# VectorE runs three pieces ahead instead of five in the narrow expert blocks

### What is the reference?

```python
def moe_swiglu(xn, router_w, wg, wu, wd):
    ...
    def expert_block(args):
        xb, e = args
        return (jax.nn.silu(xb @ wg[e]) * (xb @ wu[e])) @ wd[e]

    y_rows = lax.map(expert_block, (x_rows, block_expert)).reshape(n_rows, D)
    y = jnp.zeros((N, D), xn.dtype).at[row_token].add(y_rows * row_gate[:, None].astype(xn.dtype))
    return y.reshape(B, S, D)
```

### What was edited?

In narrow blocks each of VectorE's small operations now stands behind two pieces fewer. At the end of a narrow block the last unit's `hidden_lo` stands ahead of the next block's pieces 0 and 1 instead of behind them. ScalarE's and TensorE's orders and all of the work stay as they were.

```diff
@@ def expert_block(b, n, narrow, follows, first=False):  (VectorE)
             at = AHEAD
+            lead = AHEAD - 2 if narrow else AHEAD
             nb = narrow_place(b)
             for s, (g, up, units) in enumerate(GROUPS):
                 pieces = 2 * units
                 if first and s == 2:
                     seat_all()
-                expert_los(b, at, min(g + pieces + AHEAD, EP), narrow)
-                at = min(g + pieces + AHEAD, EP)
+                expert_los(b, at, min(g + pieces + lead, EP), narrow)
+                at = min(g + pieces + lead, EP)
                 if s:
                     hidden_lo(b, 2 * s - 2, narrow)
...
-                expert_los(b, at, min(up + units + AHEAD, EP), narrow)
-                at = min(up + units + AHEAD, EP)
+                expert_los(b, at, min(up + units + lead, EP), narrow)
+                at = min(up + units + lead, EP)
                 if s:
                     hidden_lo(b, 2 * s - 1, narrow)
...
-                past = min(up + pieces + (1 if narrow else 0) + AHEAD, EP)
+                past = min(up + pieces + (1 if narrow else 0) + lead, EP)
                 expert_los(b, at, past, narrow)
                 at = past
...
             expert_los(b, at, EP, narrow)
+            early = EARLY - 2 if narrow else EARLY
             if follows is not None:
-                expert_los(later(b), 0, EARLY, follows == "narrow")
+                expert_los(later(b), 0, early, follows == "narrow")
             hidden_lo(b, EU - 1, narrow)
             if follows is not None:
                 gathered_lo(later(b), follows == "narrow")
-                expert_los(later(b), EARLY, AHEAD, follows == "narrow")
+                expert_los(later(b), early, AHEAD, follows == "narrow")
```

### What does the profiler show before the change?

The page is one execution under the profiler, slowest core; times in us unless marked ns, Lnnn a source line. Parts: engine busy times, 40 slices in busy tenths (PEclk is TensorE's granted clock), DMA queues, the critical chain, the costliest instruction groups (busy, mean ns, idle before and its releaser), DMA issues.

```text
span 1292.2 us, 16364 instructions
## 1 busy us (share of the span) xinstructions
PE 1247.1 (97%) x6366; PEld 1021.3 (79%) x6370; DVE 1089.1 (84%) x979; ACT 881.0 (68%) x777; POOL 53.7 (4%) x54
## 2 busy tenths in 40 slices
PE   7999999999999999998999999899999989999995
PEld 6989999987887887676888767688876778887764
DVE  6786555577859999999998999998899999889995
ACT  5354444454457678897777889777788977778883
POOL 0000000000000000011000002100000210000000
PEclk9999999999999999998999999899999989999997
DMA  9757666553079999999999999999999999999991
GB/s 328 259 168 244 196 196 193 191 189 128 1 279 409 403 385 384 410 401 409 409 402 377 367 409 401 409 409 401 379 365 409 402 409 409 398 371 371 409 357 52
DMA packets 146197, 422.87 MB, mean 327 GB/s; under 512 B 8768, under 2 KB 41024, under 8 KB 146112
## 3 DMA queue, kind: packets, MB, share of 16 engines
q1 hardware_dynamic: 144032, 415.83, 85.2%
q0 software_dynamic: 1072, 3.67, 0.8%
q10 hardware_dynamic: 1008, 2.24, 0.5%
HBM read 419.61 MB, written 2.10 MB: 326 GB/s over the span
## 4 chain that ended last, share of the span: by engine, by line
PE 75%; DVE 19%; issue 3%; ACT 2%; DMA 1%; DVEq 0%; ACTq 0%
PE bank L1513 55%; DVE low L1131 13%; PE bank L1891 11%; PE bank L1904 2%; PE bank L1962 2%; ACT w_hi L703 1%; DVE e_a L1431 1%; DVE low L917 1%; PE bank L1558 1%; PE bank L1741 1%; PE bank L1918 1%; PE bank L1968 1%; PE bank L1969 0%; DMA ring<-in_od_exp_wg 0%; DVE h L1387 0%
## 5 line engine op out<-in xcount | busy, mean ns | idle before, releaser
L1131 DVE TENSOR_TENSOR low<-ring,w_hi 128x2048 fp32r<-128x2048 f32 x336 | 730.1, 2211 | 67.1 <-ACT w_hi L703 66.9
L703 ACT CAST w_hi<-ring 128x2048 fp32r<-128x2048 f32 x336 | 613.1, 1850 | 115.9 <-PE bank L1513 92.9
L1513 PE MATMUL bank<-w_hi,gT_hi 128*128 128x512 f32 x448 | 177.8, 397 | 0.9 <-DVE gT_lo L1369 0.9
L1513 PE MATMUL bank<-low,gT_hi 128*128 128x512 f32 x448 | 176.7, 394 | 0.0
L1513 PE MATMUL bank<-w_hi,gT_lo 128*128 128x512 f32 x448 | 176.1, 393 | 0.0
L1891 PE MATMUL bank<-w_hi,gT_hi 128*128 128x512 f32 x400 | 161.2, 403 | 0.0
L1891 PE MATMUL bank<-low,gT_hi 128*128 128x512 f32 x400 | 160.7, 402 | 0.0
L917 DVE TENSOR_TENSOR low<-ring,w_hi 128x2048 fp32r<-128x2048 f32 x55 | 124.7, 2286 | 15.7 <-ACT w_hi L601 15.5
L1513 PE MATMUL bank<-xT_hi,w_hi 128*128 128x256 f32 x448 | 124.1, 277 | 0.0
L1513 PE MATMUL bank<-xT_lo,w_hi 128*128 128x256 f32 x448 | 123.7, 276 | 0.0
L1513 PE MATMUL bank<-xT_hi,low 128*128 128x256 f32 x448 | 123.7, 276 | 0.0
(11 more groups left out here) (286 smaller groups left out, 1740.8 us busy)
## 6 DMA issues: line engine op xcount, KB each, us to landing
ring<-in_od_exp_wg SPq DMA_DIRECT2D x112, 1024.0 KB, 9.9
ring<-in_od_exp_wu SPq DMA_DIRECT2D x112, 1024.0 KB, 11.2
ring<-in_od_exp_wd SPq DMA_DIRECT2D x112, 1024.0 KB, 10.5
ring<-in_ev_ffn_wg SPq DMA_DIRECT2D x11, 1024.0 KB, 5.4
ring<-in_ev_ffn_wu SPq DMA_DIRECT2D x11, 1024.0 KB, 5.4
ring<-in_ev_ffn_wd SPq DMA_DIRECT2D x11, 1024.0 KB, 4.9
ring<-in_ev_w_in SPq DMA_DIRECT2D x9, 1024.0 KB, 11.9
ring<-in_od_w_qkv SPq DMA_DIRECT2D x5, 1024.0 KB, 5.1
```

What stands on the lines that cost most here:

```text
L703: nc.scalar.copy(w_hi[:, (FRONT + q) % SPLITS, c], ring[q % RING][:, c]).then_inc(hi_ready, 1)
L1131: nc.vector.tensor_tensor(low[q % RING][:, c], ring[q % RING][:, c], w_hi[:, (FRONT + q) % SPLITS, c].bitcast(F32), ALU.subtract).then_inc ...
L1513: ins = mm(dst, fixed, moving, start=start and i == 0, stop=stop and i == 2)
```

### What were the times without the change?

| quantity | before |
|---|---|
| median of three runs | 1294.91 us (1294.16 to 1295.12) |
| the profiled execution, its own time | 1294.06 us |
| its span in the profile | 1292.2 us |
| TensorE matmul busy | 1247.1 us (97%) |
| VectorE busy | 1089.1 us (84%) |
| ScalarE busy | 881.0 us (68%) |
| VectorE's low parts of expert pieces | 336 pieces, 730.1 us |
| chain that ended last, by engine | PE 75%, DVE 19%, issue 3%, ACT 2% |

### What did the forecast say?

It took TensorE and VectorE as both nearly full in narrow blocks, and TensorE as the limit in wide ones. About 5 us from each of three narrow blocks plus 2 us from the last, 17 us together, gave 1278 us, range 1269 to 1289.

### Faster or slower?

The edit saved 1.2% of the run time.

The changed kernel takes 1280.55 us (median of four, 1278.18 to 1281.07) against 1295.01 us for the kernel before in the same comparison (four runs, 1294.16 to 1297.66). The ratio is 0.9881 with a 95% interval of 0.9862 to 0.9900: 14.5 us less.

What follows compares the result with a forecast made beforehand.

Steps and rivals of the forecast that it cites:

- TensorE's waits behind hidden_lo: Narrow block: TensorE loses 4.4 us before unit 5's transposes, of which 2 to 3 us stays, and 1.0 us before last down product.
- VectorE's work is the limit, and only its order changes: Narrow block: VectorE's work stays the same, busy 36.63 of 38 us and 45.30 of 46 us; unit 4's and last hidden_lo come earlier.
- About 5 us for each of the first three narrow blocks, 2 us for the last: Gain forecast per narrow block, 17 us together; the last has no next block's pieces to pass.
- The waits that VectorE was to get at three pieces' lead: Narrow block: VectorE waits for TensorE at the first add to h, counted at 3 us, where before it had pieces to continue.
- The wide block makes up what VectorE carries over: Following wide block: TensorE's, 123.00 us, with VectorE idle for 13 us, so a delay VectorE carries over is made up there.
- Some 2 us of low clock in a block: Narrow block's last 18 us: TensorE's pause drops its granted clock to 0.88, costing some 2 us more.
- The forecast's 17 us: Total gain forecast: about 5 us for each of the first three narrow blocks and 2 us for the last.
- The way to the other side: Narrow blocks: VectorE's new waits outweigh the gain, TensorE starves, clock stays low; 1303 us at 2 us lost a block; slower 0.06.

### Why was the prediction right, and where a step of it missed?

The kernel was forecast at 1278 us and takes 1280.55 us; it was forecast faster, and it is.

**TensorE's waits behind hidden_lo: right.** The forecast said that a narrow block loses TensorE time in two places, 4.4 us before the transposes of unit 5 and 1.0 us before the last unit's down product, because VectorE took `hidden_lo` behind pieces that nobody needed yet. After the change the waits are 1.9 us and 0.5 us; the first was forecast to stay at 2 to 3 us.

**VectorE's work is the limit, and only its order changes: right, and the main cause.** A narrow block ends when VectorE has reached the last `hidden_lo`, plus 4.3 us for that operation and the two down pieces that need it. With the change that operation starts 92.40 us into the block instead of 97.83 us, and the block takes 96.71 us instead of 102.12 us. It takes both parts: with the shorter lead alone the kernel took 1295.97 us, no faster than before (ratio 1.0002), since TensorE's wait moved to the last down product and grew there to 4.9 us, with the low clock behind it; with the early last `hidden_lo` alone it took 1290.1 us, since the 4.4 us wait stayed. Together they give 14.5 us.

**About 5 us for each of the first three narrow blocks, 2 us for the last: right.** The trace shows 5.4 us each and 2.0 us. The waits that VectorE was to get at three pieces' lead are there, 3.1 us at the first add to `h` as counted, and 1.0 us at a `hidden_lo`. They cost little: with the lead of five kept in the first two groups they vanished, and the block shrank by only 0.5 us, because VectorE, being further ahead, waited for TensorE and ScalarE at other points.

**The wide block makes up what VectorE carries over: wrong, 1.1 us a block.** The forecast took a wide block as TensorE's, with 13 us of slack on VectorE. But the slack is a sum over 123 us, and the deficit meets a fixed point 23 us in: TensorE needs the first add to `h` before it scatters the next part into the same bank, and in VectorE's order that add stands behind eleven pieces. With the change TensorE is ready for this point 22.7 us after the block's start and goes on only at 23.6 us, when the add is done. TensorE's timeline of the changed kernel shows it (start, length, operation, in brackets the idle time before it):

```profile
625.07 0.39 PE L1515 MATMUL bank<-low,gT_hi 128*128 128x512 f32 x1
626.34 0.47 PE L1970 MATMUL bank<-ey_hi,pickT 128*128 128x512 f32 x1 [0.88 <-DVE h L1387]
```

and VectorE's timeline of the same stretch has the add as the last thing before it:

```profile
610.97 1.41 DVE L1449 SCALAR_TENSOR_TENSOR ey_lo<-bank,gate_slot,ey_hi 128x512 fp32r<-128x512 f32 x2
612.29 13.30 DVE L1131 TENSOR_TENSOR low<-ring,w_hi 128x2048 fp32r<-128x2048 f32 x6
625.50 0.69 DVE L1387 TENSOR_TENSOR h<-h,bank 128x512 f32<-128x512 f32 x1
```

A wide block takes 124.0 us instead of 122.9 us, 3.35 us over the three. From the matmul before the wait to the one after it 1.27 us pass instead of 0.23 us, which is most of the 1.1 us. With the early last `hidden_lo` alone the wide blocks took 122.8 us and TensorE had no such wait, as VectorE was less far behind it: it was through with the block's first five pieces 7.1 us after TensorE's start there, and 8.3 us after it with the change. With the lead kept at five in the first two groups it was 8.3 us again, and the wait of 0.9 us was there again too. No run moved this add forward, so that the 1.1 us can be had back is not shown.

**Some 2 us of low clock in a block: there, but not to be added.** The profile before shows the granted clock at 0.97 over the stretch with the 4.4 us wait and 0.88 over the one after. Its matmuls directly behind the wait, in TensorE's timeline of the kernel before:

```profile
587.26 1.08 PE L1962 MATMUL bank<-ident,e_a 128*128 128x128 f32 x4 [4.40 <-DVE eT_hi L1377]
588.00 0.77 PE L1918 MATMUL bank<-fold_in,fold 128*128 128x512 f32 x1
588.57 0.63 PE L1891 MATMUL bank<-w_hi,gT_hi 128*128 128x512 f32 x1
589.00 0.63 PE L1891 MATMUL bank<-low,gT_hi 128*128 128x512 f32 x1
...
592.40 0.40 PE L1891 MATMUL bank<-low,eT_hi 128*128 128x512 f32 x1
592.64 0.39 PE L1891 MATMUL bank<-w_hi,eT_hi 128*128 128x512 f32 x1
```

They start 0.43 us apart and then 0.23 us apart, so nine of them cost 1.8 us; with the transposes and the fold ahead of them TensorE lost 2.4 us, since the work from this wait to the next took 14.0 us here and 11.7 us with the change. But TensorE still came early to the last down product and waited there, 1.0, 0.9 and 0.7 us in the first three narrow blocks, while each of them took 102.1 us: the low clock lengthened the block only as far as it fed VectorE's idle time. With the early last `hidden_lo` alone, where no wait stands behind it, it counted for more: in the first two narrow blocks of that kernel the wait of 4.4 us was the same, but the granted clock over the last 20 us was 0.83 and 0.91, VectorE's second gap behind it was 1.13 and 0.54 us, and the blocks took 100.89 and 100.05 us. Where the low clock stood behind the last wait, with the shorter lead alone, it went straight into the time: from the last `hidden_lo` on, the three blocks took 6.9, 6.3 and 5.9 us instead of 4.3 us. The two spacings are those of the clock's two levels, 1.2 and 2.4 GHz. The Trainium skill, page "TensorE: Matmul & The Clock Gate", section "Wait — 56ns, not 53.3ns?", gives 426.7 ns for 512 columns at the lower level, with which 0.43 us agrees, and 215.7 ns at the higher, where this case's trace shows 0.23 us.

**The sum.** 16.3 us from three narrow blocks and 2.0 us from the last, less 3.35 us in the wide ones, make 14.9 us; the measured medians differ by 14.5 us. The profiled executions differ by 12.9 us, as that of the changed kernel began its first narrow block 2.0 us later, in a part that the change doesn't touch. The forecast's 17 us counted 1.3 us too little of gain in the narrow blocks and nothing for the loss in the wide ones, so one miss covers part of the other.

The way to the other side, many small starvations and a clock that stays low, did not come: the granted clock is 1.00 in all three stretches of the narrow block after.

### What carries over to other kernels?

Where two engines are both nearly full, ask not how long the producer runs ahead but which of its small operations the other engine waits for next, and place that one just ahead of the work that isn't needed yet. Removing one such wait can move it to the next point of the same order: the gain is read at the last operation that the block's end depends on, and two reorderings can be worth nothing and 5 us alone and 14.5 us together. Slack summed over the following stage doesn't cover a deficit that meets a fixed sync point early in it.

### What did the runs show of the hardware?

In the narrow blocks a wait of TensorE of 1.9 us left its granted clock at 1.00. Waits of 4.4 and 4.9 us were followed by some nine and thirteen matmuls at half speed in the first narrow block, and with only unit 4's `hidden_lo` moved forward a wait of 2.9 us was followed by seven (0.43 us apart, granted clock 0.50) and came with a low clock in all four narrow blocks. A long wait is not the only thing that goes with a low clock: in the changed kernel it was 0.53 over a group of 16 small gather matmuls with 0.3 us of idle time right ahead of them.

Not expected was that the same loss counts so differently by place. Behind the 4.4 us wait of the kernel before it was 2.4 us, and TensorE then waited 1.0 us for VectorE all the same; behind the last wait of a block up to 2.6 us went straight into the time.
